# Seven block products for projection chunks 1 to 3 of the second mixer

**Profile.** How to read it: one execution, slowest core, us unless ns; L and a number is a source line. 1 busy time by engine, 2 the same in 40 slices (tenths; PEclk the granted TensorE clock), 3 DMA queues, 4 the chain that set the end, 5 groups by cost and what they waited for, 6 DMA issues and landing times. The chain is left out here.

```text
span 2000.4 us, 24337 instructions
## 1 busy us (share of the span) xinstructions
PE 1904.5 (95%) x10042; PEld 878.1 (44%) x10042; DVE 524.1 (26%) x1057; ACT 358.2 (18%) x655; POOL 133.1 (7%) x210
## 2 busy tenths in 40 slices
PE   8999999999999999999999999999999998988888
PEld 6688667433333333333333333345455333333233
DVE  4588535321221212221212122232433100000001
ACT  1755412100000000000000000124441111001111
POOL 2532220000000000000000000100020000000000
PEclk9999999999999999999999999999999999999999
DMA  9974623999999999999999999945356999999997
GB/s 334 365 251 156 218 98 156 400 426 421 428 427 429 429 428 428 429 429 428 428 429 429 428 428 429 409 152 176 103 205 234 401 428 427 427 429 429 428 429 321
DMA packets 110072, 712.57 MB, mean 356 GB/s; under 512 B 14682, under 2 KB 34532, under 8 KB 72376
## 3 DMA queue, kind: packets, MB, share of 16 engines
q1 hardware_dynamic: 110008, 711.67, 87.0%
HBM read 710.55 MB, written 1.10 MB: 356 GB/s over the span
## 5 line engine op out<-in xcount | busy, mean ns | idle before, releaser
L2105 PE MATMUL ps<-ring,arena 128*64 128x512 f32 x1536 | 337.2, 593 | 9.8 <-DMA ring<-in_moe_w_gu 9.8
L2105 PEld LDWEIGHTS ps<-ring,arena 128*64 128x64 f32 x1536 | 109.0, 137 | 231.9 <-issue 208.5
L3420 PE MATMUL ps<-ring,arena 128*32 128x512 f32 x768 | 172.8, 615 | 20.5 <-DMA ring<-in_w_gate 18.5
L2135 PE MATMUL ps<-ring,arena 128*64 128x512 f32 x768 | 168.9, 592 | 0.0
L2167 ACT ACTIVATE arena<-arena 128x512 f32<-128x512 f32 x32 | 20.2, 630 | 754.6 <-DVE arena L2203 754.6
L2594 PE MATMUL ps<-ring 128*128 128x512 f32 (+1 forms) x320 | 137.6, 579 | 0.7 <-ACT ring L2989 0.6
L2105 PE MATMUL ps<-arena 128*64 128x512 f32 x512 | 113.2, 593 | 3.3 <-DMA arena<-in_moe_w_gu 3.3
L1381 PEld LDWEIGHTS ps<-arena 128*128 128x128 f32 x832 | 96.0, 192 | 34.5 <-issue 32.7
L3420 PEld LDWEIGHTS ps<-ring,arena 128*32 128x32 f32 x768 | 45.5, 113 | 139.9 <-issue 139.0
L2203 DVE TENSOR_SCALAR arena<-ps 128x512 f32<-128x512 f32 x32 | 22.1, 691 | 314.3 <-PE ps L2105 314.3
L1381 PE MATMUL ps<-arena 128*128 128x128 f32 x832 | 104.0, 280 | 0.2
(11 more groups left out here) (624 smaller groups left out, 2074.0 us busy)
## 6 DMA issues: line engine op xcount, KB each, us to landing
ring<-in_moe_w_gu SPq DMA_DIRECT2D x96, 2048.0 KB, 25.4
ring<-in_moe_w_down SPq DMA_DIRECT2D x48, 2048.0 KB, 28.3
arena<-in_moe_w_gu SPq DMA_DIRECT2D x31, 2048.0 KB, 24.1
ring<-in_w_gate SPq DMA_DIRECT2D x26, 2048.0 KB, 25.9
ring<-in_w_down SPq DMA_DIRECT2D x24, 2048.0 KB, 24.5
ring<-in_w_up SPq DMA_DIRECT2D x22, 2048.0 KB, 30.4
ring<-in_w_in SPq DMA_DIRECT2D x19, 2048.0 KB, 11.3
arena<-in_moe_w_down SPq DMA_DIRECT2D x15, 2048.0 KB, 30.8
```

Of the source, the lines that this page charges most:

```text
L2105: last = M.matmul(ps[halves[j], 4 + which, :], xgT[buf][:, k, CAP * ee:CAP * ee + CAP], w[k2][:, at:at + 512], start=(first and k == 0), s ...
L2135: last = M.matmul(ps[halves[j], 6, :], yT[:, k % KH, halves[k // KH]], w[k % KH][:, 512 * j:512 * j + 512], start=False, stop=(k == 2 * KH ...
L3420: last = M.matmul(ps[quads[e], 4 + which, :], xgT[:, k, quads[e]], w[e][k], start=(k == 0), stop=(k == KD - 1))
```

**Starting point.**

| | before |
|---|---|
| time, median of 3 runs | 2004.33 us |
| the profiled execution: its time, its span | 2002.11 us, 2000.4 us |
| TensorE matmuls (PE), busy | 1904.5 us, 95% |
| VectorE (DVE), ScalarE (ACT), GpSimd (POOL), busy | 524.1, 358.2, 133.1 us |
| line 2594, the projection's matmuls | 137.6 us in 320 instructions |
| granted TensorE clock, mean | 0.989 of full speed |
| DMA | 712.57 MB, mean 356 GB/s |

**Computes.**

```python
def rms_norm(x, g):
    xf = x.astype(jnp.float32)
    y = xf * lax.rsqrt(jnp.mean(xf * xf, axis=-1, keepdims=True) + EPS)
    return (y * g.astype(jnp.float32)).astype(x.dtype)

def hybrid_mixer_2(u, positions, w_in, ...):
    z = u @ w_in                 # u: 256 x 1024, w_in: 1024 x 4904
    (nsa_q, k_c, v_c, k_s, v_s, k_w, v_w, nsa_g,
     g_q, g_k, g_v, g_a, g_r, m_a, m_b) = jnp.split(z, np.cumsum(IN_SPLITS)[:-1].tolist(), axis=-1)
    y_a = nsa_attention(nsa_q, k_c, v_c, k_s, v_s, k_w, v_w, nsa_g, positions, ...) @ w_proj_nsa
    y_b = gla_attention(g_q, g_k, g_v, g_a, g_r, gla_w_a2, gla_b_a, gla_norm_g) @ w_proj_gla
    mixed = jax.nn.sigmoid(m_a) * y_a + jax.nn.sigmoid(m_b) * y_b
    return mixed @ w_out

def second_block(x, ...):
    u = rms_norm(h, g_mix[layer])
    h = h + hybrid_mixer_2(u, ...)
    h = h + hier_moe(rms_norm(h, g_ffn[layer]), ...)     # 32 experts
    return rms_norm(h, g_final)
```

**Modification.** For chunks 1 to 3 the product of 256 tokens, 1024 features and 512 columns is split into halves in all three directions. Instead of eight block products of 128 tokens, 512 features and 256 columns there are seven, by Winograd's form of Strassen's scheme. VectorE forms four sums of token blocks (`uS`) once; GpSimd forms four sums of weight blocks in each chunk, one of them in place. Each product is 4 matmuls of 256 columns. Products that share a partial sum go on adding to what stands in a PSUM bank; ScalarE copies out three partial sums on the way (`take_part`), VectorE adds three (`add_part`), ScalarE takes the last (`take_last`). The block tokens are transposed inside chunk 2, chunk 3 is cut by the products of the compression as before (four of its seven products ahead of them). The counters of the second expert stage are taken from the cleared ones earlier in the program text.

```diff
@@ -2303,6 +2303,14 @@
     ssx = small[:, 230:234]
     ss3 = small[:, 230:232]

+    uS = ar(B + 7168, 4, 4, P)
+    wide_sums = {1: (ar(B + 5120, 4, 256), ar(9512, 4, 256), ar(10536, 4, 256)),
+                 2: (ar(4608, 4, 256), ar(5632, 4, 256), ar(B + 3072, 4, 256))}
+    wide_sums[3] = wide_sums[1]
+    FAST = (1, 2, 3)
+    FAST_BANKS = {1: (0, 1), 2: (2, 3), 3: (4, 5)}
+    top, bottom, left, right = slice(0, 4), slice(4, 8), slice(0, 256), slice(256, 512)
+
     NH, NG, DH, NCB = 8, 2, 64, 15
     s_w2 = sem("compression_parameters_loaded")
     s_pos = sem("positions_loaded")
@@ -2311,6 +2319,11 @@
     s_fs = sem("norm_squares_ready")
     s_fr = sem("norm_roots_ready")
     s_un = sem("weighted_sums_ready")
     s_rn = sem("norm_reciprocals_ready")
     s_uT = sem("normed_again_transposed")
     s_uTd = sem("normed_again_first_taken")
@@ -2481,6 +2494,7 @@
                 + [(one(w_up, e).rearrange("(p k) n -> p k n", k=KD), KD, 512) for e in quad]
                 + [(one(w_d2, e).rearrange("(p k) n -> p k n", k=4), 4, 1024) for e in quad])

+    cleared.extend(spent)
     loads2 = ExpertLoads("experts2", gate_up_down2, 3 * QUAD, 2, 2, MAXP2,
                          [((10752, 2048), (24576, 1024), (22720, 1024)), ((0, 2048), (4096, 2048))])
     quads = [slice(CAP2 * e, CAP2 * (e + 1)) for e in range(QUAD)]
@@ -2564,6 +2578,19 @@
         G.tensor_copy(fold_blocks[:, :, 0:16], pick[:, 0:32].rearrange("p (g n) -> p g n", g=2)).then_inc(s_fb, 1)
         pool.wait_ge(s_uT, 2)
         G.memset(Fc.rearrange("p a b c -> p (a b c)"), 0.0).then_inc(s_m9, 1)
+        pool.wait_ge(s_xr, 2)
+        pool.wait_ge(s_fs, 4)
+        for j in FAST:
+            w = rb2.arrived(pool, j)
+            w2_, w3_, w4_ = wide_sums[j]
+            if j == 3:
+                pool.wait_ge(s_z, 4)
+            gg(G.tensor_tensor(w3_, w[:, bottom, right], w[:, top, right], ALU.subtract))
+            G.tensor_tensor(w[:, top, right], w[:, top, right], w[:, top, left], ALU.subtract).then_inc(s_wT, 1)
+            pool.wait_ge(s_wT, 3 * FAST.index(j) + 1)
+            G.tensor_tensor(w2_, w[:, bottom, right], w[:, top, right], ALU.subtract).then_inc(s_wT, 1)
+            pool.wait_ge(s_wT, 3 * FAST.index(j) + 2)
+            G.tensor_tensor(w4_, w[:, bottom, left], w2_, ALU.subtract).then_inc(s_wT, 1)
         pool.wait_ge(s_acc, 1)
         G.memset(negcap[:, 0:256], -80.0).then_inc(s_cap, 1)
         G.memset(negcap[:, 256:512], 1e4).then_inc(s_cap, 1)
@@ -2595,6 +2622,44 @@
             if ks[-1] == KD - 1:
                 last.then_inc(s_z, 1)

+        def part(bank, lhs, rhs, opens=False):
+            for k in range(4):
+                last = M.matmul(ps[:, bank, 0:256], lhs[:, k, :], rhs[:, k, :], start=(opens and k == 0), stop=(k == 3),
+                                skip_group_check=True)
+            return last
+
+        def fast_first(j, w, between=None):
+            a_, c_ = FAST_BANKS[j]
+            n = FAST.index(j)
+            part(a_, uT[:, top, 0:P], w[:, top, left], True).then_inc(s_wz, 1)
+            pe.wait_ge(s_wT, 3 * n + 1)
+            part(c_, uS[:, 0, :, :], w[:, top, right], True).then_inc(s_wz, 1)
+            if between:
+                between()
+            pe.wait_ge(s_wT, 3 * n + 2)
+            pe.wait_ge(s_wza, 3 * n + 1)
+            part(a_, uS[:, 1, :, :], wide_sums[j][0]).then_inc(s_wz, 1)
+            pe.wait_ge(s_wza, 3 * n + 2)
+            part(c_, uS[:, 3, :, :], w[:, bottom, right]).then_inc(s_wz, 1)
+
+        def fast_second(j, w):
+            a_, c_ = FAST_BANKS[j]
+            n = FAST.index(j)
+            pe.wait_ge(s_wza, 3 * n + 3)
+            part(a_, uS[:, 2, :, :], wide_sums[j][1]).then_inc(s_wz, 1)
+            pe.wait_ge(s_wzd, 3 * n + 1)
+            part(c_, uT[:, bottom, 0:P], w[:, bottom, left], True).then_inc(s_wz, 1)
+            pe.wait_ge(s_wT, 3 * n + 3)
+            pe.wait_ge(s_wzd, 3 * n + 2)
+            part(a_, uT[:, bottom, P:2 * P], wide_sums[j][2]).then_inc(s_z, 2)
+
+        def block_tokens():
+            pe.wait_ge(s_zt2, 4)
+            for kv in range(2):
+                for tt in range(T):
+                    last = both_groups(6 + kv, tt, C2.KC + 128 * kv)
+            last.then_inc(s_c9, 1)
+
         def both_groups(bank, t, c0):
             return M.transpose(ps[:, bank, t * P:(t + 1) * P], z[:, t, c0:c0 + NG * DH], ident[:, :])

@@ -2655,21 +2720,19 @@
                                    un[:, t, k * P:(k + 1) * P], ident[:, :])
             last.then_inc(s_uT, 1)
         pe.wait_ge(s_uTd, 2)
-        for u in range(FIRST):
-            j, t = divmod(u, 2)
-            if u == 1:
+        w = rb2.take(pe)
+        for t in range(T):
+            if t == 1:
                 pe.wait_ge(s_uTt, 2)
-            if u == 2:
-                pe.wait_ge(s_xr, 2)
-            if t == 0:
-                w = rb2.take(pe)
-            if u == 5:
-                pe.wait_ge(s_zt2, 4)
-                for kv in range(2):
-                    for tt in range(T):
-                        last = both_groups(6 + kv, tt, C2.KC + 128 * kv)
-                last.then_inc(s_c9, 1)
-            unit(j, t, UNIT_BANKS[u], w)
+            unit(0, t, UNIT_BANKS[t], w)
+        pe.wait_ge(s_xr, 2)
+        w = rb2.take(pe)
+        pe.wait_ge(s_uS, 4)
+        fast_first(1, w)
+        fast_second(1, w)
+        w = rb2.take(pe)
+        fast_first(2, w, block_tokens)
+        fast_second(2, w)

         pe.wait_ge(s_rq, 1)
         for hp in range(4):
@@ -2677,10 +2740,9 @@
                 last = M.transpose(ps[:, hp // 2, (hp % 2) * 256 + t * P:(hp % 2) * 256 + (t + 1) * P],
                                    z[:, t, P * hp:P * hp + P], ident[:, :])
         last.then_inc(s_q9, 1)
-        j, t, bank = EARLY[0]
         w = rb2.take(pe)
-        pe.wait_ge(s_zt2, 5)
-        unit(j, t, bank, w)
+        pe.wait_ge(s_zt2, 2)
+        fast_first(3, w)
         pe.wait_ge(s_F, 1)
         for kv in range(2):
             wc = rb2.take(pe)
@@ -2693,9 +2755,7 @@
             for t in range(T):
                 last = both_groups(2 + br, t, C2.KS + 256 * br)
         last.then_inc(s_k9, 1)
-        j, t, bank = EARLY[1]
-        pe.wait_ge(s_zt2, 6)
-        unit(j, t, bank, w)
+        fast_second(3, w)
         pe.wait_ge(s_fb, 1)
         pe.wait_ge(s_cpt, 1)
         for at in range(4):
@@ -2919,6 +2979,22 @@
             act.wait_ge(s_z, taken[0])
             A.activation(z[:, t, 512 * j:512 * j + n], ps[:, bank, 0:n], ACT.Copy, scale=ssx[:, 2 + t:3 + t]).then_inc(s_zt2, 1)

+        def take_part(j, i):
+
+            n = FAST.index(j)
+            bank = FAST_BANKS[j][i == 1]
+            t, at = ((0, 0), (1, 256), (0, 256))[i]
+            act.wait_ge(s_wz, 6 * n + i + 1)
+            A.activation(z[:, t, 512 * j + at:512 * j + at + 256], ps[:, bank, 0:256], ACT.Copy,
+                         scale=ssx[:, 2 + t:3 + t]).then_inc(s_wza, 1)
+
+        def take_last(j):
+            taken[0] += 2
+            act.wait_ge(s_z, taken[0])
+            act.wait_ge(s_wzd, 3 * FAST.index(j) + 3)
+            A.activation(z[:, 1, 512 * j:512 * j + 256], ps[:, FAST_BANKS[j][0], 0:256], ACT.Copy,
+                         scale=ssx[:, 3:4]).then_inc(s_zt2, 2)
+
         def take_doubled(dst, bank):

             for g in range(NG):
@@ -2956,16 +3032,23 @@
         act.wait_ge(s_rn, 1)
         act.wait_ge(s_ang, 1)
         A.activation(trig.rearrange("p a b c -> p (a b c)"), trig.rearrange("p a b c -> p (a b c)"), ACT.Sin).then_inc(s_trig, 1)
-        for u in range(5):
-            take_unit(u // 2, u % 2, UNIT_BANKS[u])
+        for t in range(T):
+            take_unit(0, t, UNIT_BANKS[t])
+        for i in range(3):
+            take_part(1, i)
+        take_last(1)
+        for i in range(2):
+            take_part(2, i)
         act.wait_ge(s_c9, 1)
         take_doubled(cT2, 6).then_inc(s_c9t, 1)
-        take_unit(2, 1, UNIT_BANKS[5])
+        take_part(2, 2)
+        take_last(2)
         act.wait_ge(s_zt2, 6)
         A.activation(sg_nsa, z[:, :, C2.GATE:C2.GATE + 24], ACT.Sigmoid).then_inc(s_sg9, 1)
         act.wait_ge(s_q9, 1)
         A.activation(qT2, banks(0, 2, 4, 256), ACT.Copy).then_inc(s_q9t, 1)
-        take_unit(*EARLY[0])
+        for i in range(3):
+            take_part(3, i)
         act.wait_ge(s_cmp, 2)
         A.activation(hid_parts, ps[:, 7, :].rearrange("p (a b) -> p a b", a=2), ACT.Copy).then_inc(s_cpt, 1)
         act.wait_ge(s_k9, 1)
@@ -2976,7 +3059,7 @@
                 at = 2 * kv + k
                 A.activation(hidT[:, at, :].rearrange("p (a b) -> p a b", a=2), rep(ps[:, 7, DH * at:DH * at + DH], 2),
                              ACT.Gelu_apprx_tanh, bias=posT[:, 32 + at:33 + at]).then_inc(s_hg, 1)
-        take_unit(*EARLY[1])
+        take_last(3)
         exponentials(0)
         take_unit(*EARLY[2])
         for n in range(NU):
@@ -3094,6 +3177,25 @@
         V.reciprocal(ssx, ssx).then_inc(s_rn, 1)
```

(34 more changed lines are left out.)

**After the run.** Slower: a run takes 0.91% more time than it did.

The changed kernel takes 2021.41 us (2019.68 to 2024.17, 6 runs) against 2004.37 us (2000.58 to 2006.19, 6 runs) of the kernel before: a ratio of 1.0091, 95% interval 1.0081 to 1.0102. It is slower by about 17 us where 4 us less were forecast. The profiled execution took 2023.10 us, its span is 2021.4 us.

A forecast was written before the change was run, and what follows sets the result against it. TensorE was taken to bound chunks 1 to 3: 1.36 us less a chunk, 4.1 us over three (5.1 at exactly half pace), with 0.5 us taken for stalls. Forecast 2000.2 us, 4.1 less than 2004.33, range 1998.4 to 2003.2 us.

The forecast's parts named there:

- the bound and the gain: Chunks 1 to 3: TensorE's matmuls run without a gap; seven products for eight save 4.1 us, or 5.1 at half pace.
- a shift would reach the end: After chunk 3: what follows is released by TensorE, the experts' weights included, so the saving reaches the kernel's end.
- the sums' own time: GpSimd's weight sums take 2.36 us each; chunk 1's first two are there by 1305 and 1308 us, before about 1310.
- the added work mostly hides: Chunks 1 to 3: GpSimd's sums, VectorE's token sums and the copies between products mostly fit into slack; 0.5 us for stalls.
- ScalarE is busy with chunk 0 until 1311.35 us: Chunk 1, the tightest place: ScalarE's first copy after chunk 0 ends about when TensorE asks for it.
- The 0.5 us set aside for stalls: Chunks 1 to 3: allowance for copies between products, which have one product, about 1.75 us, to hide in.
- the rival's victim: GpSimd's sums double beside busy VectorE; TensorE stands some 11 us in chunk 3; about 2010 us; slower by over 0.2%: 0.09.

**Why the prediction was wrong.**

**The main cause.** GpSimd's twelve weight sums hold up VectorE, and the seven products leave TensorE no room to wait out the delay. Neither part costs anything alone: with the sums left out and the seven products kept the kernel took 2001.02 us, with the sums alone added to the kernel before 2004.03 us, each beside 2004.13 us before; together they took 2021.41 us beside 2004.37 us, 1.0091 of the time before. While a sum of 2.34 us runs, nearly every instruction of VectorE's angle arithmetic takes 2.2 to 2.4 us in place of 0.2 to 0.3 us. The angles took 16.1 us (1308.35 to 1324.43) in place of 3.4 us. ScalarE has their sine ahead of chunk 0's units and of the first copy in its program, so this copy came at 1327 us, and chunk 1's third product, which goes on adding in the bank that is copied, stood 14.1 us for it. Chunk 3's sums did the same to VectorE's rotation of queries and keys, behind which VectorE's additions stand: 4.3 us more. TensorE's granted clock fell to 0.50 in these waits, and the four products right behind them took 5.8 us too long. These 24.2 us, less the 5 us that seven products save over eight, are nearly all of the loss: from the end of chunk 0 to the end of chunk 3 the profiled execution took 19.5 us more than before.

**Right: the bound and the gain.** TensorE was taken to bound chunks 1 to 3, and products of 256 columns were put at 0.215 to 0.221 us an instruction, 4.1 to 5.1 us less in all. They measured 0.216 us, and with the sums left out TensorE ran these chunks without a gap, in 4.95 us less than before, and the kernel was 3.8 us faster by the ratio (0.9971 to 0.9991). That a shift would reach the end came true of the delay: 20.9 us at the end of chunk 3, 21.0 us at the end of the kernel.

**Right, but beside the point: the sums' own time.** They were put at 2.36 us each and ahead of TensorE's need; they took 2.3 to 2.7 us, and TensorE waited for none.

**Wrong: "the added work mostly hides".** This is the step that failed. The step asked of each added instruction whether its own engine was free and whether its result came in time. VectorE and ScalarE were left with their times of before beside a GpSimd that now worked for nearly 20 us on end (1303.04 to 1322.76). "ScalarE is busy with chunk 0 until 1311.35 us" was read from a run in which GpSimd stood idle from 1300.36 to 1309.97 us, while VectorE computed the angles; it became 1327.3 us. The 0.5 us set aside for stalls stands against 24.2 us, 18.4 of waits and 5.8 of slow products.

**Wrong: the rival's victim.** The way to a slower time that was named had GpSimd's sums take twice as long beside a busy VectorE. It was the other way round: the sums kept their length, 2.3 to 2.7 us, and VectorE's small instructions grew about tenfold, from 0.21 to 2.23 us for one of 128x96. Here the engine with the short instructions lost nearly all, since nearly each of its own beside a sum took about as long as the whole sum.

The Trainium skill states an exclusion of this kind in "SBUF — State Buffer", section "Who interferes with whom": VectorE and GpSimd share one pair of ports, a VectorE instruction with two SBUF inputs, or in a mode that uses both ports, and a GpSimd instruction that reads SBUF exclude each other, and the loser waits until the other instruction has ended. The runs agree: with the sums cut into four, a VectorE instruction of 128x64 took 0.77 us in place of 2.3 to 2.4 for the same bytes. The angles' first instructions read one tile only; that they ran in a mode of both ports no view shows, only that they were held up (7.13 us for three). The Trainium skill makes an exception, in the same section of "SBUF — State Buffer", of VectorE instructions with at most one input in SBUF outside those modes. The runs agree there too: in the kernel with the sums in quarters the addition of a partial sum, which reads one tile of SBUF and one of PSUM, took 0.48 us beside a running sum, as long as it took in the changed kernel with no sum beside it.

**Wrong within the study:** the kernel before with the sums alone was expected at 2010 to 2017 us and took 2004.03 us. The delay was there, the angles ending at 1324.4 us, but from the start of chunk 0 the kernel before computes five units ahead of its first need of ScalarE, 34.9 us of work, where the change allows two units and two products, 17.2 us.

**What to carry to other kernels.**

Before you give GpSimd work in a stretch where VectorE computes in SBUF (the on-chip memory that `arena` and `ring` lie in), read in the timeline which VectorE instructions will run beside it, and count one whole GpSimd instruction for each of them; cut GpSimd's work into short instructions if it has to be there (a quarter of the length took the loss from 17 to some 8 us here; it did not go away, since more of VectorE's instructions then run beside GpSimd). Then see how long TensorE can go on without the engines that are delayed: a scheme that saves products but needs a copy or an addition after every one or two gives up the lead that hid such delays. A delay that costs nothing in the old schedule can cost all of the gain, and more, in the new one, as it did here.

**What the runs showed of the hardware that was not expected.**

- VectorE beside GpSimd: three instructions of 128x32 took 7.13 us beside sums of 1024 elements and 2.25 us beside quarters; without sums 0.79 us. GpSimd lost little, 2.34 to 2.67 us a sum.
- Short GpSimd instructions took longer in sum: four quarters took 3.13 to 3.98 us, one whole sum 2.34 to 2.67 us. The added time is mostly the quarters' own: each took at least 0.72 us, and four took 3.14 us (from 1326.76) beside two VectorE additions that they did not hold up.
- A wait of TensorE costs more than its length: behind 14.1 us of standing the granted clock was at 0.50 (1.2 of 2.4 GHz) for the first product, 3.6 us in place of 1.7, and it was back at 1.00 within 6.6 us. Behind waits of 4.30 us, and of 5.84 us in the kernel with quartered sums, it was at 0.50 too; behind that kernel's wait of 3.25 us it stayed at 1.00.
